# Transposing normalised tiles by DMA instead of by TensorE in a streaming encoder layer

### Which function is being tuned?

```python
def _rmsnorm(x, g):
    x32 = x.astype(jnp.float32)
    y = x32 * lax.rsqrt(jnp.mean(x32 * x32, axis=-1, keepdims=True) + EPS)
    return (y * g.astype(jnp.float32)).astype(x.dtype)

def _trunk_layer(x, c, ...):
    mod = jax.nn.silu(c) @ w_ada + b_ada
    sh1, sc1, gt1, sh2, sc2, gt2 = [m[:, None, :] for m in jnp.split(mod, 6, axis=-1)]
    h = _rmsnorm(x, norm1_g) * (1 + sc1) + sh1          # first norm
    proj = h @ w_in
    ...                                                 # attention, convolution, gates
    x = x + gt1 * ((g_a * y_a + g_b * y_b) @ w_out)     # output projection
    h2 = _rmsnorm(x, norm2_g) * (1 + sc2) + sh2         # second norm
    gate, up = jnp.split(h2 @ w_ffn_up, 2, axis=-1)     # D = 1024, D_FF = 2816
    x = x + gt2 * ((jax.nn.silu(gate) * up) @ w_ffn_down)
```

### What does the change do?

The tiles of both second norms and of the first norm of half 1 are no longer transposed by TensorE. SyncE issues one transposing DMA for each normalised tile (128 x 1024 bf16, 256 KB), from SBUF straight into its place in `hT`; ScalarE or VectorE then scales and shifts it there in place. The first norm of half 0 stays on TensorE. The three PSUM banks of the transposes go to the matmul ring (eight banks instead of five) in the output projection, the first up blocks and the down projection. In the second norm the scale-and-shift comes three tiles behind the output projection instead of two.

```diff
 def pe_out_and_norm2(self, s):
-            if t >= 2:
-                transposes(t - 2)
-        self.pe_up_block(s, 0, 5)
-        self.pe_up_block(s, 1, 5)
-        transposes(7)
-        self.pe_up_block(s, 2, 5)
-        self.pe_up_block(s, 3, 5)
-        transposes(8)
-                ps = self.claim(self.ring(0, 5), key, self.sig("dve_out"))
+                ps = self.claim(self.ring(0, 8), key, self.sig("dve_out"))
 def pe_ffn_down(self, s):
-                bank[t] = self.claim(self.ring(0, 5), key, self.sig("dve_down"))
+                bank[t] = self.claim(self.ring(0, 8), key, self.sig("dve_down"))
-            if kh == 1:
-                if s == 0 and turn - 1 in self.norm1_turns():
-                    self.pe_norm1_tile(1, self.norm1_turns()[turn - 1])
-                turn += 1
 def act_out(self, s):
-                act.wait_ge(self.sig("pe_out"), ("ht", s, t))
-                self.act_scale_shift(self.bank(("ht", s, t)).bitcast(BF16), t, 8, s, 2, 3, done, ("ht", s, t))
+                act.wait_ge(self.sig(f"ht_landed{t % 4}"), (s, t))
+                self.act_scale_shift(self.normalised_tile(t), t, 8, s, 2, 3, done, ("ht", s, t))
         for t in range(9):
-            if t >= 2:
-                finish(t - 2)
+            if t >= 3:
+                finish(t - 3)
             act.wait_ge(self.sig("pool_out"), ("x1", s, 1, t))
             self.act_square(self.X1[:, t, :], self.sqb2, self.stat_slot(2, s, t), done, (s, t))
         self.act_up_block(s, 0)
+        finish(6)
         self.act_up_block(s, 1)
-        finish(7)
         self.act_up_block(s, 2)
-        self.act_up_block(s, 3)
         finish(8)
 def dve_out(self, s):
         def normalise(t):
             if t >= 4:
-                dve.wait_ge(self.sig("pe_out"), ("ht", s, t - 4))
+                dve.wait_ge(self.sig(f"ht_landed{t % 4}"), (s, t - 4))
...
-            if t >= 2:
-                finish(t - 2)
+            if t >= 3:
+                finish(t - 3)
         normalise(8)
+        self.dve_up_block(s, 0)
+        self.dve_up_block(s, 1)
         finish(7)
-        for turn in range(4):
-            self.dve_up_block(s, turn)
-        finish(8)
 def sync_program(self):
             self.sp_gate(s, 0)
+            self.sp_norm2(s)
 def sp_x_tiles(self, s):
             if t >= 3:
                 sp.wait_ge(self.sig("act_norm1"), ("sq", s, t - 3))
                 sp.wait_ge(self.sig("dve_norm1"), ("xn", s, t - 3))
+                self.sp_norm1_transpose(t - 3)
             self.fetch(self.xsl[t % 3], rows, f"x_landed{t % 3}", (s, t))
...
+            for t in range(NT - 3, NT):
+                self.sp_norm1_transpose(t)
+    def sp_norm1_transpose(self, t):
+        sp = self.sp
+        d = self.sig(f"xt_landed{t % 2}")
+        sp.wait_ge(self.sig("pe_up"), ("up", 0, 65))
+        sp.wait_ge(self.sig("dve_norm1"), ("xn", 1, t))
+        self.nc.sync.dma_start_transpose(out=self.normalised_tile(t), in_=self.normalised(1, t)).then_inc(d.sem, d.count(t, 16))
+    def sp_norm2(self, s):
+        sp = self.sp
+        for t in range(9):
+            d = self.sig(f"ht_landed{t % 4}")
+            sp.wait_ge(self.sig("dve_out"), ("xn", s, t))
+            self.nc.sync.dma_start_transpose(out=self.normalised_tile(t), in_=self.xnb2[t % 4]).then_inc(d.sem, d.count((s, t), 16))
+    def normalised_tile(self, t):
+        return self.hT[:, :, 128 * t:128 * t + 128]
```

More of the change, by code:

```diff
@@ L700, in pe_out_and_norm2 @@
         pe.wait_ge(self.sig("pool_gate"), (s, 7, 2))
[L702 to L708, removed]
         for t in range(9):
@@ L719, in pe_out_and_norm2, with pe_up_block @@
                     self.slot_used(s, f"wo{gi}", done, key)
-            if t >= 2:
-                transposes(t - 2)
-        self.pe_up_block(s, 0, 5)
-        self.pe_up_block(s, 1, 5)
-        transposes(7)
-        self.pe_up_block(s, 2, 5)
-        self.pe_up_block(s, 3, 5)
-        transposes(8)
     def pe_ffn_up(self, s):
-        for turn in range(4, 66):
-            self.pe_up_block(s, turn, 8)
+        for turn in range(66):
+            self.pe_up_block(s, turn)
             if s == 0 and self.up_order()[turn] in ((5, 1, 2), (6, 1, 2)):
                 self.pe_row(1, self.up_order()[turn][0] - 5, self.ring(0, 8))
-    def pe_up_block(self, s, turn, banks):
+    def pe_up_block(self, s, turn):
         nc, pe = self.nc, self.pe
@@ L744, in pe_up_block @@
             key = (part, s, turn)
-            ps = self.claim(self.ring(0, banks), key, self.sig(by))
+            ps = self.claim(self.ring(0, 8), key, self.sig(by))
             for kc in range(8):
@@ L755, in pe_ffn_down @@
         bank = {}
-        turn = 0
         for ch, t, kh in self.down_order():
@@ L809, in act_square, with act_scale_shift @@
         i.then_inc(done.sem, done.count(("rt",) + key))
-    def act_scale_shift(self, ps, t, last, s, A, B, done, key):
+    def act_scale_shift(self, x, t, last, s, A, B, done, key):
         nc = self.nc
@@ L814, in act_scale_shift @@
             for o0, o1, b in self.batches(s, t, last):
-                i = nc.scalar.activation(out=self.hT[:, c, 128 * t + o0:128 * t + o1], in_=ps[:, c * 128 + o0:c * 128 + o1], func=AF.Identity,
+                i = nc.scalar.activation(out=self.hT[:, c, 128 * t + o0:128 * t + o1], in_=x[:, c, o0:o1], func=AF.Identity,
                                          bias=self.modT[:, B, c, b:b + 1], scale=self.modT[:, A, c, b:b + 1])
@@ L834, in act_norm1_finish @@
             act.wait_ge(self.sig("dve_mod"), ("mod", 1, 1))
[L835 to L838, removed]
+            if s == 0:
+                act.wait_ge(self.sig("pe_norm1"), ("xt", s, t))
+                x = self.bank(("xt", s, t)).bitcast(BF16).rearrange("p (c t) -> p c t", c=8)
+            else:
+                act.wait_ge(self.sig(f"xt_landed{t % 2}"), t)
+                x = self.normalised_tile(t)
+            self.act_scale_shift(x, t, 9, s, 0, 1, done, ("xt", s, t))
     def stat_slot(self, which, s, t):
@@ L1017, in act_out @@
         self.act_up_block(s, 0)
+        finish(6)
         self.act_up_block(s, 1)
-        finish(7)
         self.act_up_block(s, 2)
-        self.act_up_block(s, 3)
         finish(8)
     def act_ffn_up(self, s):
-        for turn in range(4, 66):
+        for turn in range(3, 66):
             self.act_up_block(s, turn)
@@ L1147, in dve_normalise, with dve_scale_shift @@
         i.then_inc(done.sem, done.count(("xn",) + key))
-    def dve_scale_shift(self, ps, t, last, s, A, B, done, key):
+    def dve_scale_shift(self, x, t, last, s, A, B, done, key):
         nc = self.nc
@@ L1152, in dve_scale_shift @@
             for o0, o1, b in self.batches(s, t, last):
-                i = nc.vector.tensor_scalar(out=self.hT[:, c, 128 * t + o0:128 * t + o1], in0=ps[:, c * 128 + o0:c * 128 + o1],
+                i = nc.vector.tensor_scalar(out=self.hT[:, c, 128 * t + o0:128 * t + o1], in0=x[:, c, o0:o1],
                                             scalar1=self.modT[:, A, c, b:b + 1], scalar2=self.modT[:, B, c, b:b + 1],
@@ L1162, in dve_norm1_finish @@
             dve.wait_ge(self.sig("dve_mod"), ("mod", 1, 1))
[L1163 to L1166, removed]
+            if s == 0:
+                dve.wait_ge(self.sig("pe_norm1"), ("xt", s, t))
+                x = self.bank(("xt", s, t)).bitcast(BF16).rearrange("p (c t) -> p c t", c=8)
+            else:
+                dve.wait_ge(self.sig(f"xt_landed{t % 2}"), t)
+                x = self.normalised_tile(t)
+            self.dve_scale_shift(x, t, 9, s, 0, 1, done, ("xt", s, t))
     def dve_norm1_tile(self, s, t):
@@ L1170, in dve_norm1_tile @@
         if s == 1 and t >= 2:
-            dve.wait_ge(self.sig("pe_norm1"), ("xt", s, t - 2))
+            dve.wait_ge(self.sig(f"xt_landed{t % 2}"), t - 2)
         x = self.xs0[t] if s == 0 else self.xsl[t % 3]
@@ L1432, in finish @@
                 dve.wait_ge(self.sig("dve_mod"), ("mod", 4, 1))
-                dve.wait_ge(self.sig("pe_out"), ("ht", s, t))
-                self.dve_scale_shift(self.bank(("ht", s, t)).bitcast(BF16), t, 8, s, 2, 3, done, ("ht", s, t))
+                dve.wait_ge(self.sig(f"ht_landed{t % 4}"), (s, t))
+                self.dve_scale_shift(self.normalised_tile(t), t, 8, s, 2, 3, done, ("ht", s, t))
         turn = 0
@@ L1455, in dve_out @@
                 normalise(t - 1)
-            if t >= 2:
-                finish(t - 2)
+            if t >= 3:
+                finish(t - 3)
         normalise(8)
+        self.dve_up_block(s, 0)
+        self.dve_up_block(s, 1)
         finish(7)
-        for turn in range(4):
-            self.dve_up_block(s, turn)
-        finish(8)
     def dve_ffn_up(self, s):
-        for turn in range(4, 66):
+        for turn in range(2, 66):
             self.dve_up_block(s, turn)
@@ L1719, in sp_x_tiles @@
         if s == 1:
-            sp.wait_ge(self.sig("pe_out"), ("ht", 0, 8))
+            for t in range(5, 9):
```

(1 more changed line is left out.)

### What did one profiled run look like?

The page is one execution under the profiler, slowest core; times in us unless marked ns, Lnnn a source line. Parts: engine busy times, 40 slices in busy tenths (PEclk is TensorE's granted clock), DMA queues, the critical chain, the costliest instruction groups (busy, mean ns, idle before and its releaser), DMA issues.

```text
span 1373.7 us, 28181 instructions; the slowest of 8 cores (1362.9 to 1373.7 us)
## 1 busy us (share of the span) xinstructions
PE 1299.5 (95%) x10000; PEld 739.2 (54%) x10000; DVE 591.3 (43%) x1610; ACT 532.9 (39%) x1430; POOL 322.0 (23%) x435
## 2 busy tenths in 40 slices
PE   1799999999999999999999999999999989999997
PEld 1465555555664565565445655555655456666443
DVE  0355666476226422223473466655822632222125
ACT  1545667454115511113262376654621541111012
POOL 1103444210335200001221244432023510000121
PEclk9999999999999999999999999999999999999999
DMA  9916554578651433764527354547333153344223
GB/s 169 226 37 135 108 101 90 100 200 155 115 102 32 80 74 62 154 143 107 134 108 153 76 119 94 107 98 220 63 62 63 32 111 74 62 75 95 51 55 126
DMA packets 36262, 143.11 MB, mean 104 GB/s; under 512 B 7385, under 2 KB 9433, under 8 KB 26389
## 3 DMA queue, kind: packets, MB, share of 16 engines
q0 software_dynamic: 12432, 83.65, 34.3%
q1 hardware_dynamic: 23693, 57.67, 14.7%
HBM read 193.56 MB, written 11.40 MB: 149 GB/s over the span
## 4 chain that ended last, share of the span: by engine, by line
PE 85%; DMA 5%; ACT 3%; DVE 3%; issue 2%; POOL 1%; SPq 1%; POOLq 0%; DVEq 0%; ACTq 0%
PE psum_all L747 24%; PE psum_all L692 17%; PE psum_all L765 11%; PE psum_all L610 10%; PE psum_all L477 5%; DMA wsl<-wg 5%; PE psum_all L629 5%; PE psum_all L559 3%; PE psum_all L716 2%; PE psum_all L545 2%; PE psum_all L576 2%; DVE hT L1153 1%; ACT arena L805 1%; POOL arena L1650 1%; PE psum_all L484 1%
## 5 line engine op out<-in xcount | busy, mean ns | idle before, releaser
L747 PE MATMUL psum_all<-hT,wsl 128*128 128x384 bf16 x2112 | 345.3, 326 | 7.3 <-DMA wsl<-wg 3.2
L747 PEld LDWEIGHTS psum_all<-hT,wsl 128*128 128x128 bf16 x2112 | 205.8, 98 | 145.2 <-issue 10.3
L1478 DVE TENSOR_TENSOR arena<-psum_all,arena 128x384 bf16<-128x384 f32 x132 | 73.4, 557 | 261.9 <-PE psum_all L747 250.8
L765 PE MATMUL psum_all<-wsl,arena 128*128 128x512 bf16 x792 | 172.9, 379 | 0.0
L1035 ACT ACTIVATE arena<-psum_all 128x384 bf16<-128x384 f32 x132 | 64.8, 492 | 263.8 <-PE psum_all L747 260.7
L1598 POOL TENSOR_TENSOR arena<-arena 128x384 bf16<-128x384 f32 (+2 forms) x152 | 125.4, 846 | 150.4 <-DVE arena L1267 150.4
L894 ACT ACTIVATE arena<-arena 128x193 f32<-128x193 f32 x288 | 127.7, 445 | 80.6 <-DVE arena L1260 80.4
L298 POOL DMA_DIRECT2D wsl<-wg x68 | 37.5, 551 | 500.6 <-PE psum_all L747 241.8
L610 PE MATMUL psum_all<-hT,wsl 128*128 128x416 bf16 (+2 forms) x768 | 146.1, 336 | 0.0
L692 PE MATMUL psum_all<-hT,wsl 128*128 128x384 bf16 x768 | 141.3, 327 | 3.9 <-DMA wsl<-wg 1.7
L692 PE MATMUL psum_all<-arena,wsl 128*128 128x384 bf16 x768 | 141.4, 327 | 0.0
(11 more groups left out here) (119 smaller groups left out, 1364.1 us busy)
## 6 DMA issues: line engine op xcount, KB each, us to landing
wsl<-wg POOLq DMA_DIRECT2D x68, 1024.0 KB, 10.3
arena<-xp SPq DMA_DIRECT2D x34, 512.0 KB, 11.0
wsl<-wd POOLq DMA_DIRECT2D x8, 1408.0 KB, 9.9
yp<-arena SPq DMA_DIRECT2D x16, 512.0 KB, 2.7
arena<-arena SPq DMA_DIRECT2D x64, 78.2 KB, 2.4
arena<-arena SPq DMA_DIRECT2D x64, 78.2 KB, 2.2
arena<-arena SPq DMA_DIRECT2D x64, 78.1 KB, 2.8
arena<-arena SPq DMA_DIRECT2D x64, 78.1 KB, 2.2
```

What stands on the lines that cost most here:

```text
L747: m = nc.tensor.matmul(ps[:, 0:384], lhsT=v[:, kc, c0:c0 + 128], rhs=self.hT[:, kc, n0:n1], start=(kc == 0), stop=(kc == 7))
L765: m = nc.tensor.matmul(bank[t][:, :], lhsT=self.actT[:, 11 * kh + kc, 128 * t:128 * t + 128], rhs=v[:, kc, :], start=(kh == 0 and kc == 0) ...
L1478: i = nc.vector.tensor_tensor(out=self.actT[:, 2 * gi + fc, n0:n1], in0=self.bank(key)[:, 0:384], in1=self.sgs[turn % 2], op=ALU.mult)
```

### How fast was the old version?

| | us |
|---|---|
| time, median of 3 runs (lowest to highest) | 1377.02 (1376.55 to 1378.97) |
| profiled execution: its own time | 1375.19 |
| profiled execution: span of the slowest core | 1373.7 |
| spans of the eight cores | 1362.9 to 1373.7 |
| TensorE matmuls busy | 1299.5 (95% of the span) |
| VectorE / ScalarE / GpSimd busy | 591.3 / 532.9 / 322.0 (43% / 39% / 23%) |

### What happened to the run time?

New time over old: 1.0165, so slower.

With the change the kernel takes 1.0165 times the time before, 95% interval 1.013 to 1.0201: it is slower by 1.65%, some 23 us. The executions that the ratio uses took 1395.55 to 1403.77 us (before: 1376.13 to 1378.97 us).

The account below looks back on a forecast made before the run. TensorE was taken to bound both stretches changed. From 1377 us, 9 us were taken off for the down projection and 6 us for the two second norms, giving 1362 us, range 1352 to 1385.

Parts of the forecast that it names:

- the landing time: Each 256 KB transposing DMA into hT was estimated to land in 4 to 6 us, from an SBUF copy and a load.
- some 8 us between normalisation and scale-and-shift: Second norm: scale-and-shift about two tiles behind normalisation, some 8 us, more in the down projection; landings would fit.
- the load of up-weights at 455.04 us: After the output projection TensorE waits for this 9.55 us load, issued behind GpSimd's last addition; TensorE work removed earlier only lengthens the wait.
- TensorE work removed from the down projection: Down projection of half 0: 80 transposes between the matmuls, 6.1 us, nearly all of which should come back.
- A further 2.7 us there: After the down projection's transposes: TensorE stood from 669.84 to 672.56 us for an unnormalised tile, a wait only the transfer now has.
- the 9 us forecast for this stage: Down projection: 6.1 us of transposes plus TensorE's wait from 669.84 to 672.56 us, counted together as 9 us.
- An earlier end of GpSimd's additions: Second norms: VectorE does one scale-and-shift fewer before its last product, so additions end earlier; 3 us in each half, 6 together.
- Reading SBUF instead of PSUM: Second norms: VectorE reading SBUF was to help GpSimd's additions end earlier, within the 3 us counted for each half.
- The way to lose: Landings of 11 us hold VectorE before scale-and-shifts, delaying additions and weight load: about 1.2 us for each of 18 tiles, about 1390 us.
- the 17 us of transposes: TensorE work of the 224 transposes taken away, 80 in the down projection and 144 in the second norms: some 17 us.

### Why was the prediction wrong?

Forecast were 1362 us, a range of 1352 to 1385 us and a chance of 0.22 for slower. Measured were 1395.6 to 1403.8 us.

The step that failed is the landing time: "4 to 6 us", one number for all 28 transposes, taken from copies and loads with no regard to what runs beside them, and from it that some 8 us between normalisation and scale-and-shift suffice. On the slowest core twenty landings were shorter than that, 3.0 to 3.7 us. But the last two of each second norm took 14.7 to 16.8 us, and two of the first norm 18.6 and 22.8 us. Where the loss sits is shown by moving work back: with tiles 7 and 8 of the second norms and the whole first norm of half 1 back on TensorE, the kernel takes 0.9979 of the time before instead of 1.0165, with 14 transposes still on DMA. Why the last tiles of the second norms are late is shown too: with all transposes on DMA but the weight loads held behind them, they land in 3.0 to 4.9 us, and TensorE then waits for the weights instead (1397.2 us).

The main cause is therefore that the transposes under way beside weight loads land 12 to 20 us later than the others on the slowest core (14.7 to 22.8 us instead of 3.1), exactly where TensorE or the engines that serve it have no slack. In the second norms TensorE waits for tiles 7 and 8 themselves: its seventh up block needs them, and 15.2 us of its idle time in the up blocks end with their scale-and-shift. In the first norm it waits by way of other engines: VectorE and ScalarE work in order, stand before a tile that has not landed, and owe the drains and squares of the down projection when the projections of half 1 want their PSUM banks, which costs TensorE 14.3 us on the slowest core. Beside tiles 5 and 6 a load of weights and a load of x were under way; no run held these back, so that they make the two late is read from the trace and not shown by an experiment. How late tile 5 lands differs from core to core, and the time from the start of the projections to their 101st matmul follows it in the profiled execution:

| core | 1 | 3 | 4 | 2 | 6 | 0 | 5 | 7 |
|---|---|---|---|---|---|---|---|---|
| landing of tile 5, us | 7.5 | 12.4 | 12.7 | 12.8 | 13.2 | 17.7 | 18.3 | 22.8 |
| first 100 projection matmuls, us (16.2 before) | 17.9 | 23.0 | 23.5 | 23.4 | 23.9 | 27.9 | 29.2 | 32.1 |

On core 1 the down projection and these 100 matmuls together take 103.4 us, 4.3 less than before: there the move pays. But the metric is the slowest core, and in four of the five profiled executions with the first norm's transposes on DMA that is the one on which tile 5 landed last, after 22.8 to 24.6 us. With only the second norms' last tiles on TensorE the kernel is at 1.0084, with only the first norm there at 1.0094.

The collision could be seen beforehand: the prediction itself used the load of up-weights at 455.04 us, issued behind GpSimd's last addition, as a reason why TensorE work saved there counts little. The last tile leaves VectorE 3.4 us later (454.65 against 451.25 us in the changed kernel), since its normalisation follows the same addition. The load was taken as a wait and not as traffic.

The other steps:

- TensorE work removed from the down projection comes back: shown. The stage went from 91.4 to 85.5 us, nearly the 6.1 us forecast. On seven of the eight cores more than that was spent again at the projections behind it.
- A further 2.7 us there, from a stretch of the chain without TensorE: misread. TensorE went on with matmuls from 660.16 to 672.2 us and idled 0.36 us; the chain had only passed to another engine. Of the 9 us forecast for this stage, 3 were never there. TensorE's own timeline before the change (start, length, instruction, count, idle before):

```profile
660.16 12.03 PE L765 MATMUL psum_all<-wsl,arena 128*128 128x512 bf16 x55
672.56 0.61 PE L461 MATMUL psum_all<-identb,arena 128*128 128x128 bf16 x8 [0.36 <-DVE arena L1146]
```

- An earlier end of GpSimd's additions, 3 us: right in size. The loads are issued at 451.25 instead of 455.04 us, from a stage that began 0.7 us earlier, so 3.1 us. Reading SBUF instead of PSUM is hardly a part of it: an instruction of the scale-and-shift over 128 x 128, eight to a tile, takes VectorE 305 ns instead of 331, and ScalarE 479 ns instead of 467. It brought no time, since tile 8 lands after the weights.
- The way to lose, late landings at 1390 us: the right quantity, the wrong place. It let each of 18 tiles land after 11 us, at 1.2 us of delay a tile, and expected later additions and loads; in fact the additions end earlier, and six tiles of 15 to 23 us do the harm. That its 1390 us came near the measured time is luck. The chance of 0.22 for slower was low for a cost that no row of the profile measured beside loads.
- A cost put at nothing: with the scale-and-shift one tile later, TensorE waits 6.6 us for tile 5 in the two second norms on the slowest core, also with the late tiles back on TensorE.

What the idle time leaves behind adds to the loss: the same matmuls run slower after it. After the 8.2 us that TensorE stood before 475.2 us its granted clock is 0.50, its lower level of 1.2 GHz, for some 6 us, and the six up blocks from there take 18.4 us instead of 15.6. All in all the matmuls of the up blocks and the projections, the same in number, are busy 352.3 and 84.7 us instead of 345.3 and 82.9 us. That is 8.8 us of the 17 us of transposes that were to be saved, and one reason why TensorE's busy time fell by no more than 7.5 us (stretch table: PE, PEld, DVE, ACT, POOL busy, clock, DMA share, GB/s):

```profile
475.00:481.00 6.00, 5.77 (x19) 2.69 (x20) 1.96 (x4) 1.71 (x4) 0.00 (x0) 0.50 0.00 0
```

### What carries over to other kernels?

A transfer put in the place of compute must be costed with the traffic that is under way when it is issued, above all the last ones of a stage, which often go out together with the next stage's loads: ask what else the same event releases. Here a 256 KB transfer beside two 1 MB loads took about as long as they did (14.8 and 16.8 us, beside loads of 10.2 and 16.1 us, on the slowest core). What paid was to leave these few tiles on the compute engine and give DMA the ones that land in quiet; holding the loads back only moved the wait, and issuing the transfer well ahead of the loads was not tried. A gap of an engine in a chain of waits is not idle time of that engine; look at its own timeline before counting it as a gain.

### What did the runs show of the hardware?

- A transposing DMA of 128 x 1024 bf16 from SBUF to SBUF lands in 3.0 to 3.2 us when nothing else runs; a plain copy in its place, which leaves the transposition out, takes 2.9 us in pieces of 256 B and 2.3 us in pieces of 2 KB. In one tile's landing alone on core 1, 700 to 704 us, these are 1,056 packets:

```profile
q1 hardware_dynamic: 1056, 0.26, 33.1%
```

- Beside two weight loads the small packets, once they have begun, get about one turn for each large one, 112 against 145 packets in the changed kernel from 456 to 462 us, for 0.03 against 1.06 MB:

```profile
q0 software_dynamic: 145, 1.06, 96.5%
q1 hardware_dynamic: 112, 0.03, 3.3%
```

  The Trainium skill, page "DMA: Bandwidth & Descriptors", section "Queues, rings and completion order", says that each DMA engine takes its queues in turn, a packet at a time. These rows agree, and so do 60 packets against 60 in 2 us when plain copies in pieces of 2 KB met the loads. The packet that the Trainium skill means there is a group of descriptors, typically 9 to 17; whether a packet of the trace is such a group, no run here shows.
- Where a transpose, a load of x and a load of weights met in the down projection, packets took long and moved little: from 688 to 692 us on core 7, 82 packets of the transposing queue, 0.02 MB, took 98.6% of the 16 engines' time. That is 0.77 us for a packet (98.6% of 4 us on 16 engines, over 82), where the quiet ones above took 0.02 us. With the load's 34.2% the shares add to over 100%, so the packets of the two queues overlap in time. On core 1 the same tile landed in 7.5 us. Why some cores fall into this and others do not was not tried, nor whether a plain copy would there.

```profile
q1 hardware_dynamic: 82, 0.02, 98.6%
q0 software_dynamic: 21, 0.17, 34.2%
```
